# Chunk stage of a hybrid layer: VectorE's side operations one a step, rope's temporary in tmp, SP at level 3, output gates with their pairs as a stretch at the end

## The edit

- `along` steps a unit and runs one given operation per step. VectorE's rope, statistics (spread), levelling (level), scaling of v (decayed), gated sums (gated) and the retention head's end (finish) become generators with a `yield` between operations; they used to run in a row at a unit's end. The head's end of head h now lies in the unit of the second rope of head h + 1.
- Rope's temporary is `tmp[j]` in place of `sw`, which `onat` shares.
- TensorE turns `onat` (rt) behind the first product of the rg unit, not ahead of it.
- The scaled state SP is made at level 3 of the chunk, not behind level 5.
- Two steps are added ahead of the last chunk's tail, and `mix` counts 188 main steps, not 186.
- The four output gates leave the side generator and the stage: `out_part` runs behind the mark "out", and `out_pair` does KH times the gate and the split of pair p in the unit of gate p + 1; pair 3 falls in the first unit of the third branch product, whose 8 products go by k (both outputs in turn), not output by output.

```diff
+    def along(self, *ops):
+
+        ops = itertools.chain(*ops)
+        for _ in self.steps():
+            next(ops, None)
+            yield
+        drain(ops)
+
...
         for c in range(4):
             for g in range(2):
                 yield from self.chunk(l, c, g)
+        yield
+        yield
         self.tail(l, 3, 1)
         yield
         self.tail_end(l, 3, 1)
...
-    def gemm(self, keys, name, index, col, xh, xl, ready, rota, nk=8, pieces=None):
-
-        wh, wl, i = self.unit(name, index, pieces or t_pieces(col, 0, nk, len(keys)))
-        for g, key in enumerate(keys):
-            bank = self.bank(rota, key)
-            for k in range(nk):
-                c = slice((g * nk + k) * 128, (g * nk + k + 1) * 128)
-                self.wait_ge(*ready(k))
-                t = self.three(bank[:, :], wh[:, c], wl[:, c], HALF(xh, k), HALF(xl, k), k == 0, k == nk - 1)
-                if k == nk - 1:
-                    t.then_inc(*(self.up(key, ("used", i)) if g == len(keys) - 1 else self.up(key)))
-                yield
+    def gemm(self, keys, name, index, col, xh, xl, ready, rota, nk=8, by_k=False):
+
+        wh, wl, i = self.unit(name, index, t_pieces(col, 0, nk, len(keys)))
+        order = [(g, k) for k in range(nk) for g in range(len(keys))] if by_k else [(g, k) for g in range(len(keys)) for k in range(nk)]
+        banks = {}
+        for g, k in order:
+            if k == 0:
+                banks[g] = self.bank(rota, keys[g])
+            c = slice((g * nk + k) * 128, (g * nk + k + 1) * 128)
+            self.wait_ge(*ready(k))
+            t = self.three(banks[g][:, :], wh[:, c], wl[:, c], HALF(xh, k), HALF(xl, k), k == 0, k == nk - 1)
+            if k == nk - 1:
+                t.then_inc(*(self.up(keys[g], ("used", i)) if g == len(keys) - 1 else self.up(keys[g])))
+            yield
 
...
         side = itertools.chain(self.retained(l), weave(itertools.chain(
-            self.retention(l), self.last_gates(l), self.branch(l, 1, 2), self.out_gates(l)), self.adas_of(l), 8))
-        mix(self.chunks(l), side, 186, SIDE[l])
+            self.retention(l), self.last_gates(l), self.branch(l, 1, 2)), self.adas_of(l), 8))
+        mix(self.chunks(l), side, 188, SIDE[l])
         drain(side)
         self.at(("out", l))
+        drain(self.out_part(l))
...
-                                 lambda d: (("oh", l, n, d), ("ol", l, n, d)), rota, nk=4)
+                                 lambda d: (("oh", l, n, d), ("ol", l, n, d)), rota, nk=4, by_k=n == 2 and m2 == 0)
 
...
             if h:
                 bank = self.bank(self.side3, ("rt", l, h - 1))
-                self.wait_ge(("rn", l, h - 1))
-                self.turn(bank, [k.onat[:, i * 128:(i + 1) * 128] for i in range(4)], ("rt", l, h - 1))
+            for n, _ in enumerate(self.proj(l, ("rg", l, h), 2560 + h * 128, self.side3) if h < 4 else [0]):
+                if h and n == 0:
+                    self.wait_ge(("rn", l, h - 1))
+                    self.turn(bank, [k.onat[:, i * 128:(i + 1) * 128] for i in range(4)], ("rt", l, h - 1))
+                if h < 4:
+                    yield
             if h < 4:
-                yield from self.proj(l, ("rg", l, h), 2560 + h * 128, self.side3)
                 for j in range(4):
                     bank = self.bank(self.side3, ("rs", l, h, j))
                     self.wait_ge(("rot", l, h, 0), ("rot", l, h, 1))
...
@@ -1366,15 +1382,15 @@
         drain(side)
         self.at(("ch", l))
         side = itertools.chain(self.retained(l), weave(itertools.chain(
-            self.retention(l), self.last_gates(l), self.branch(l, 1, 2), self.out_gates(l)), self.adas_of(l), 8))
+            self.retention(l), self.last_gates(l), self.branch(l, 1, 2)), self.adas_of(l), 8))
         self.paced = True
-        mix(self.chunks(l), side, 186, SIDE[l])
+        mix(self.chunks(l), side, 188, SIDE[l])
         drain(side)
+        self.at(("out", l))
+        drain(self.out_part(l))
         self.paced = False
-        self.at(("out", l))
         if l + 1 < DEPTH:
             self.mod_columns(l + 1)
-        self.rwkv_out(l)
         drain(weave(self.branch(l, 2, 8), self.rows(l + 1) if l + 1 < DEPTH else iter(()), 8))
         self.at(("wo", l))
         self.w_out(l, nxt)
@@ -1417,63 +1433,94 @@
             self.tt(sg, k.bank(("pz", l, g))[:, :], sg, ALU.mult).then_inc(*self.up(("free", ("pz", l, g))))
 
     def branch(self, l, n, gates):
-        k = self.k
+        left = ()
         for m2 in range(4):
             for m in (2 * m2, 2 * m2 + 1):
                 if m >= gates:
-                    yield from self.gate_unit(l, n, m)
-            yield from self.steps()
-            for m in (2 * m2, 2 * m2 + 1):
-                s = HALF(k.sg2, m) if n == 2 else k.tmp[m % 2][:, :]
-                acc = HALF(k.mrg, m)
-                y = ("by", l, n, m)
-                self.wait_ge(y, ("bs", l, n, m))
-                self.tt(acc if n == 0 else s, s, k.bank(y)[:, :], ALU.mult).then_inc(
-                    *self.up(("free", y), *([("bt", l, n, m)] if n == 0 else [])))
-                if n:
-                    self.wait_ge()
-                    self.tt(acc, acc, s, ALU.add).then_inc(*self.up(("bt", l, n, m)))
-                if n == 2 and m:
-                    self.lower(HALF(k.ml, m - 1), HALF(k.mrg, m - 1), HALF(k.mh, m - 1), [("mh", l, m - 1)], [("ml", l, m - 1)])
+                    yield from self.along(left)
+                    left = ()
+            yield from self.along(self.out_pair(l, 3) if n == 2 and m2 == 0 else ())
+            left = self.gated(l, n, m2)
+            if n != 1:
+                drain(left)
+        self.left = left
         if n == 2:
+            k = self.k
             self.lower(HALF(k.ml, 7), HALF(k.mrg, 7), HALF(k.mh, 7), [("mh", l, 7)], [("ml", l, 7)])
+
+    def gated(self, l, n, m2):
+
+        k = self.k
+        for m in (2 * m2, 2 * m2 + 1):
+            s = HALF(k.sg2, m) if n == 2 else k.tmp[m % 2][:, :]
+            acc = HALF(k.mrg, m)
+            y = ("by", l, n, m)
+            self.wait_ge(y, ("bs", l, n, m))
+            self.tt(acc if n == 0 else s, s, k.bank(y)[:, :], ALU.mult).then_inc(
+                *self.up(("free", y), *([("bt", l, n, m)] if n == 0 else [])))
+            yield
+            if n:
+                self.wait_ge()
+                self.tt(acc, acc, s, ALU.add).then_inc(*self.up(("bt", l, n, m)))
+                yield
+            if n == 2 and m:
+                self.lower(HALF(k.ml, m - 1), HALF(k.mrg, m - 1), HALF(k.mh, m - 1), [("mh", l, m - 1)], [("ml", l, m - 1)])
 
     def last_gates(self, l):
         for m in range(8):
             yield from self.steps()
 
-    def out_gates(self, l):
-        k = self.k
+    def out_part(self, l):
         for p in range(4):
-            yield from self.steps()
-            key = ("og", l, p)
-            self.wait_ge(("ogs", l, p))
-            self.tt(HALF(k.ogs, p), HALF(k.ogs, p), k.bank(key)[:, :], ALU.mult).then_inc(*self.up(("ogz", l, p), ("free", key)))
+            yield from self.along(self.out_pair(l, p - 1) if p else self.left)
+
+    def out_pair(self, l, p):
+
+        k = self.k
+        y, z, key = HALF(k.KH, p), HALF(k.ogs, p), ("og", l, p)
+        self.wait_ge(("ogs", l, p))
+        self.tt(z, z, k.bank(key)[:, :], ALU.mult).then_inc(*self.up(("free", key)))
+        yield
+        self.wait_ge(("cyo", (l, 3, p // 2)))
+        self.tt(y, y, z, ALU.mult).then_inc(*self.up(("oy", l, p)))
+        for _ in range(4):
+            yield
+        self.lower(HALF(k.ol, p), y, HALF(k.oh, p), [("oh", l, 2, p)], [("ol", l, 2, p)])
 
     def rope(self, l, h, j):
 
         k = self.k
         dst = (k.qr, k.kr)[j][:, :]
-        sw = k.sw[:, :]
+        sw = k.tmp[j][:, :]
         key = ("rqk", l, h, j)
         bank = k.bank(key)
         self.wait_ge(key, *((("rot", l, 0), ("rot", l, 1)) if l else (("sin", 0),)), *ALL(("ch", l)),
                      *([("rs", l, h - 1, 3)] if h else []))
         self.tt(dst, bank[:, :], k.cosr[:, :], ALU.mult).then_inc(*self.up())
+        yield
         self.tt(sw[0:64, :], bank[64:128, :], k.sinr[64:128, :], ALU.mult).then_inc(*self.up())
+        yield
         self.tt(sw[64:128, :], bank[0:64, :], k.sinr[0:64, :], ALU.mult).then_inc(*self.up(("free", key)))
+        yield
         self.wait_ge()
         self.tt(dst, dst, sw, ALU.add).then_inc(*self.up(("rot", l, h, j)))
+        yield
 
     def retained(self, l):
         k = self.k
         for _ in range(4):
             yield from self.steps()
+        self.vs = self.decayed(l)
+        next(self.vs)
+
+    def decayed(self, l):
+        k = self.k
         for t in range(4):
             key = ("rv", l, t)
             self.wait_ge(key, ("gam",), *ALL(("ch", l)))
             self.tt(V4(HALF(k.vret, t)), V4(k.bank(key)), k.gam[:, 4 * t:4 * t + 4].unsqueeze(2).broadcast_to([128, 4, 128]),
```

(125 more changed lines are left out.)

## The computation

```python
def hybrid_layer(x, c_act, positions, ...):
    mod = c_act @ w_ada + b_ada
    shift, scale, gate = jnp.split(mod[:, None, :], 3, axis=-1)
    h = rms_norm(x, norm_g) * (1.0 + scale) + shift
    proj = h @ w_in
    pool_u, pool_g, q, k, v, ret_g, rw, rw_g, gate_logits = jnp.split(proj, points, axis=-1)
    o_pool = causal_pool_mixer(pool_u, pool_w, pool_scale) * jax.nn.silu(pool_g)
    o_ret = retention(q, k, v, positions, ret_norm_g) * jax.nn.silu(ret_g)
    o_rwkv = rwkv7_time_mix(rw, shift_mu, w0, w2, a0, a2, k_k, k_a, r_k,
                            ln_w, ln_b) * jax.nn.silu(rw_g)
    branches = jnp.stack([o_pool, o_ret, o_rwkv], axis=2)
    y = jnp.einsum('btnw,nwd->btnd', branches, w_branch)
    gates = jax.nn.sigmoid(gate_logits.reshape(B, T, N_BRANCHES, D))
    merged = jnp.sum(gates * y, axis=2)
    return x + gate * (merged @ w_out)
```

## The kernel as it stood

| what | value |
|---|---|
| median of 3 runs | 3489.01 us (3485.79 to 3492.39) |
| profiled execution, its own time | 3487.3 us |
| its span | 3485.5 us |
| PE (TensorE) busy | 3327.7 us, 95% |
| PEld (weight loads) busy | 2715.6 us, 78% |
| DVE (VectorE) busy | 1725.2 us, 49% |
| ACT (ScalarE) busy | 1098.4 us, 32% |
| POOL (GpSimd) busy | 146.8 us, 4% |
| mean granted TensorE clock | 0.986 |

### One profiled run, no edit

The page is one execution under the profiler, slowest core; times in us unless marked ns, Lnnn a source line. Parts: engine busy times, 40 slices in busy tenths (PEclk is TensorE's granted clock), DMA queues, the critical chain, the costliest instruction groups (busy, mean ns, idle before and its releaser), DMA issues. The chain is left out here.

```text
span 3485.5 us, 42457 instructions
## 1 busy us (share of the span) xinstructions
PE 3327.7 (95%) x16776; PEld 2715.6 (78%) x16776; DVE 1725.2 (49%) x2526; ACT 1098.4 (32%) x1615; POOL 146.8 (4%) x204
## 2 busy tenths in 40 slices
PE   6999899989999999999999999999999999999999
PEld 5777777867778788878888768888888887678887
DVE  6655654356645553463333775333433337753334
ACT  4342223324432322233321343332233213433321
POOL 1000000001000000000000100000000001000000
PEclk9999999999999999999999999999999999999999
DMA  5222112123221111132232211323232322112232
GB/s 225 73 85 97 67 62 85 61 96 108 84 85 61 61 43 55 55 107 99 97 109 91 97 37 63 102 98 109 84 102 97 109 91 97 37 61 103 97 109 79
DMA packets 83495, 303.13 MB, mean 87 GB/s; under 512 B 9681, under 2 KB 9953, under 8 KB 83297
## 3 DMA queue, kind: packets, MB, share of 16 engines
q1 hardware_dynamic: 78064, 283.11, 23.4%
q0 software_dynamic: 5232, 17.31, 1.5%
HBM read 295.66 MB, written 4.72 MB: 86 GB/s over the span
## 5 line engine op out<-in xcount | busy, mean ns | idle before, releaser
L564 PE MATMUL bank<-hh,whi 128*128 128x512 f32 (+1 forms) x2704 | 1070.8, 396 | 23.3 <-DVE tmp L1194 5.7
L566 PE MATMUL bank<-hh,wlo 128*128 128x512 f32 (+1 forms) x2704 | 1028.8, 380 | 0.0
L565 PE MATMUL bank<-hl,whi 128*128 128x512 f32 (+1 forms) x2704 | 1027.5, 380 | 0.0
L1194 DVE TENSOR_TENSOR wlo<-raw,whi 128x1024 fp32r<-128x1024 f32 x498 | 610.4, 1226 | 774.0 <-ACT whi L2085 717.3
L2085 ACT CAST whi<-raw 128x1024 fp32r<-128x1024 f32 x498 | 523.9, 1052 | 732.4 <-PE bank L566 672.1
L564 PEld LDWEIGHTS bank<-hh,whi 128*128 128x128 f32 x2704 | 515.1, 191 | 153.3 <-issue 49.5
L566 PEld LDWEIGHTS bank<-hh,wlo 128*128 128x128 f32 x2704 | 514.2, 190 | 97.6
L565 PEld LDWEIGHTS bank<-hl,whi 128*128 128x128 f32 x2704 | 515.7, 191 | 81.3 <-issue 2.2
L564 PE MATMUL bank<-whi,fh 128*128 128x512 f32 x704 | 274.4, 390 | 0.0
L566 PE MATMUL bank<-whi,fl 128*128 128x512 f32 x704 | 273.9, 389 | 0.0
L565 PE MATMUL bank<-wlo,fh 128*128 128x512 f32 x704 | 273.9, 389 | 0.0
(11 more groups left out here) (321 smaller groups left out, 3700.6 us busy)
## 6 DMA issues: line engine op xcount, KB each, us to landing
raw<-in_W SPq DMA_DIRECT2D x514, 512.0 KB, 3.2
bc<-in_ln_g POOLq DMA_DIRECT2D x6, 512.0 KB, 4.1
bc<-in_ln_b POOLq DMA_DIRECT2D x6, 512.0 KB, 5.8
xn<-in_x SPq DMA_DIRECT2D x4, 512.0 KB, 10.0
mrg<-in_W SPq DMA_DIRECT2D x2, 1024.0 KB, 13.4
AR<-in_W SPq DMA_DIRECT2D x2, 1024.0 KB, 17.6
xn<-in_x POOLq DMA_DIRECT2D x4, 512.0 KB, 5.2
xd<-xn POOLq DMA_DIRECT2D x4, 512.0 KB, 3.4
```

The lines of the kernel that those rows point to most:

```text
L564: e.matmul(out, ah, bh, start=first, stop=False, skip_group_check=True)
L565: e.matmul(out, ah, bl, start=False, stop=False, skip_group_check=True)
L566: return e.matmul(out, al, bh, start=False, stop=last, skip_group_check=True)
L1194: return self.e.tensor_tensor(o, a, b, op)
```

## Timing with the edit

The kernel needs nearly the same time, 0.31% less.

The changed kernel takes 3479.4 us (median of 9 runs, 3475.79 to 3485.34); the kernel before took 3488.53 us in the 9 runs beside them (3485.79 to 3498.62). The ratio is 0.9969, 95% interval 0.9960 to 0.9978: 0.31% faster, some 9 to 11 us.

The account below looks back on a forecast made before the run. TensorE was taken to bound both chunk stages, with about 41 us idle. Ol 6, YN 5, SP 4 and clock 1 made 16 us, less 1 for doubt on pair 3; G balanced out. Forecast 3474 us, range 3462 to 3486.

Parts of the forecast that it names:

- SP's gain: Chunk stages: SP scaled at level 3, long before use; 4 of 6 us of TensorE's waits go.
- The branch product's wait for ol: Handover to the branch product, waits of 4.5 and 3.9 us: only pair 3 is late; 6 of 8.4 us go.
- the halving: Branch product's first unit: halving of weights issued ahead of pair 3 may cost back some of the ol gain; unsized.
- The wait for YN: Ahead of the last turn, 2.9 us in each layer: two extra side steps lie before it; 5 of 5.8 us go.
- The waits for G: Chunk stages, 8.6 us: halved by splitting blocks of side operations, 4 us gained, as much put back for new waits.
- The clock: Behind the gap at the branch product, granted clock 0.66 in 725 to 730 us: about 1 us more comes back.
- The rival named: VectorE blocks on an unready side operation, chain slips 1 us in each of 16 chunks: 3492 us; no chance of its own.

Follow-up runs that it names:

- the gates' stretch alone: Kernel before with only the output gates behind the mark, pairs 0 to 2 beside the next gate, branch product's first unit by k: 3489.98 us against 3493.92, ratio 0.9989.

## Looking back

### Why the prediction was right in its direction and wrong in where the gain lay

**Main cause.** The kernel became 0.31% faster (3479.4 us against 3488.5) because SP, the state scaled for the chunk, is made at level 3 and no longer behind level 5. That move alone took the kernel before from 3493.9 to 3481.3 us (ratio 0.9962); with it taken back the changed kernel was slower than the one before (3499.5 against 3493.5 us, ratio 1.0018). In the kernel before, SP was issued at 412.27 us of its profile, last behind a rope block and other operations that it doesn't depend on, and such places held TensorE's products six times, 6.0 us in all, and the weight loads of these products 9.7 us. No such wait is left.

**SP's gain, forecast as 4 of the 6 us waited for it: right mechanism, wrong size.** The waits went, as forecast, but the move measured 13 us alone (by its interval 9 to 18) and 17 us as the part taken back. The term was sized from the row of TensorE's products alone. The weight loads of these products waited 9.7 us for SP, and with SP's move alone the two chunk stages became 9.0 us shorter (447.8 to 441.3 and 436.4 to 433.9). With SP put back behind level 5 in the changed kernel the weight loads waited 13.4 us. The clock is the smaller part: with SP's move alone the mean granted clock of the timed runs was 0.9836, against 0.9826 in the kernel before, some 2 us by an estimate from the kernel before, whose runs lie 2.2 us apart for 0.001 of clock, and runs of the two kernels at equal granted clock lie 8 to 10 us apart. In single profiles the clock of a stretch moves with nothing changed: from 400 to 510 us it was 0.97 in the kernel before and 0.91 in the one with the gates' stretch alone, with the same chunk program and equal waits for SP there, 3.0 us. The Trainium skill, "TensorE: Matmul & The Clock Gate", Part 1 (What's actually happening), says of the gate that the slow state is the default and activity lifts it, and that its phase isn't tied to the kernel. These two profiles agree with it.

**The branch product's wait for ol, the low half of RWKV's output, of which 6 of 8.4 us were to go: this step failed.** The pairs were indeed taken off the end, but the waits of 4.5 and 3.9 us for ol became waits of 4.5 and 3.4 us for the last gate's PSUM bank. The first unit of the branch product goes by k over two banks from its start, and one of them is that of the gate. It is free only when VectorE has multiplied the gate, and a weight halving stood before that. The prediction also misread the wait: TensorE was held until the first pair was split and went on at 725.83 us, before the block's last part began at 727.90. With the gates' stretch alone the kernel took 3490.0 us against 3493.9, 0.11% (interval 0.02 to 0.21%), about 4 us by the ratio. The prediction had named the halving, but as a delay of oh and ol, which six products would cover, and not as a hold on the bank, which nothing covers. With the gate issued ahead of the halving the waits fell to 2.0 and 0.9 us and the kernel took 3473.5 us, ratio 0.9942.

**The wait for YN, of which 5 of 5.8 us were to go: less than half came.** The wait for the chunk's normalised output ahead of the last turn fell from 2.9 to 1.8 us a layer, some 2 us in all. Two more side steps before the last tail don't cover the whole chain behind the last chunk.

**The waits for G, 4 us to gain and as much to lose to new waits: the balance was right.** The longest wait for G, the masked products of a chunk, fell from 4.3 to 1.6 us, while that for retention's gate (sgr) rose from 1.5 to 4.9 us, that for the inverse (U) from 4.8 to 6.5, and G's total over both layers stayed 10.6 us. The side operations one a step, alone, measured 1.0008 (0.9999 to 1.0017). All of the change but the spread measured 0.9968, the whole 0.9969. No gain and no loss by the spread is shown.

**The clock, forecast to give back about 1 us behind the handover to the branch product: it did not.** At the handover it came back no better: 0.76 in 712 to 722 us and 0.92 in 722 to 735, behind the new wait; before it was 0.66 in 725 to 730. Over the whole profiled execution the granted clock was 0.986 in both kernels.

**The sum.** 3474 us was forecast, 3479.4 measured, inside the range of 3462 to 3486. That is luck: errors cancelled, too little for SP, too much for ol and YN. The rival named was a chain slipping by 1 us in each of 16 chunks behind side operations out of place; at that price the sum gives 3490 us, not the 3492 stated. Signs of it are there: new waits for U and sgr, and the whole change without SP's move is slower than the kernel before by 0.18%. That side operations out of place cause this is argued, not shown. It did not set the result, because SP's move outweighed it.

**Open.** The parts measured singly (SP 0.9962, the gates' stretch 0.9989, the spread 1.0008) make 0.9959, and the whole is 0.9969 (0.9960 to 0.9978); with the intervals of the parts, the difference isn't clear of noise. With all but the spread the waits for G were 15.5 us, so the order of the side work against the chunks shifts with each part; which shift costs what wasn't run down further. The two steps before the tail weren't timed alone. Multiplied, the stretch and the spread make 0.9997, but together with the two steps, without SP's move, they measured 1.0018: either the steps cost something or the parts hinder each other.

### What to carry to other kernels

For a small operation on an in-order engine, look at what it truly depends on and issue it as soon as that is there; a link of a serial chain at the end of a block of side work can hold up an engine that bounds the stage. Price such a wait by the row of the weight loads and by the stage's length too, not by the products' row alone (here 9.7 and 9.0 us against 6.0). When a consumer is let in earlier, list all that it takes at its first instruction, the output banks too, and see that what frees them isn't behind prefetch work. Spreading a block over the steps shortened the longest wait for G here and left its sum: measure the sum before keeping it.

### What the runs showed of the hardware

Short waits cost more than the row of TensorE's products says. Taking away 6.0 us of waits for SP, none over 1.8 us, gave 13 us; with 8.6 us of them put back 17 were lost. The weight loads of the same products waited 9.7 and 13.4 us.

The granted clock of the same kernel differs from run to run: 24 runs of the kernel before had 0.980 to 0.986 and took 3500 to 3485 us. 0.006 more of clock went with 13 us less, where 0.006 of 3490 us would be 21. In the profile with SP's move taken back TensorE ran almost wholly at the lower of its two levels, 1.2 GHz in place of 2.4, from 430 to 440 us (granted clock 0.52); in the one with SP's move alone the same window stood at 1.00. So one profile doesn't price the clock; the timed runs do.
